# A gap of 192 bytes behind each 8192-byte row of the weights in memory

### What does this kernel compute?

```python
for l in range(DEPTH):
    h = _rmsnorm(x, norm_mix[l])
    z = h @ w_in[l]                      # 1024 x 1280: q, k, v, pool channels
    ...                                  # windowed attention a, multi-scale pooling m
    x = x + jnp.concatenate([a, m], axis=-1) @ w_o[l]        # 1024 x 1024
    h = _rmsnorm(x, norm_ffn[l])
    x = x + (jax.nn.silu(h @ w_gate[l]) * (h @ w_up[l])) @ w_down[l]   # 1024 x 2816, 2816 x 1024
return _rmsnorm(x, norm_final)
```

### What does the change do?

The host lays 48 float32 of zeros (192 bytes) behind each row of 2048 in the four weight arrays. The arrays handed to the chip have rows 8384 bytes apart instead of 8192. The kernel's DMAs are issued by the same lines: `source[:, part]` picks the first 2048 columns (or a part of them) of each of the 128 rows, and `parts` and `piece_parts` are as before.

```diff
 PIECE = 2048
+
+GAP = 48
...
+def spaced(pieces):
+    return np.concatenate([pieces, np.zeros(pieces.shape[:-1] + (GAP,), pieces.dtype)], axis=-1)
...
-        "w_in": w_in_pieces, "w_o": w_o_pieces, "w_gu": w_gu_pieces, "w_dn": w_dn_pieces,
+        "w_in": spaced(w_in_pieces), "w_o": spaced(w_o_pieces), "w_gu": spaced(w_gu_pieces), "w_dn": spaced(w_dn_pieces),
```

### Where does the old version spend its time?

How to read it: one execution, slowest core, us unless ns; L and a number is a source line. 1 busy time by engine, 2 the same in 40 slices (tenths; PEclk the granted TensorE clock), 3 DMA queues, 4 the chain that set the end, 5 groups by cost and what they waited for, 6 DMA issues and landing times.

```text
span 282.3 us, 3295 instructions; the slowest of 8 cores (279.4 to 282.6 us)
## 1 busy us (share of the span) xinstructions
PE 249.1 (88%) x1348; PEld 162.8 (58%) x1348; DVE 128.7 (46%) x157; ACT 113.4 (40%) x166; POOL 10.6 (4%) x27
## 2 busy tenths in 40 slices
PE   0699998899999999999999999987999766865993
PEld 0434566446888888888888647425666433433442
DVE  0509107559799999998986310312111110000001
ACT  2301318468878787877674200633111100020002
POOL 2009200000000000000000000000000000000000
PEclk9999999999999999999999999999999999999998
DMA  6999999999999999999999999999999999999941
GB/s 157 295 330 329 348 326 346 326 342 333 342 322 344 333 337 342 335 348 319 349 335 339 346 326 337 337 342 341 329 340 339 333 352 330 344 339 319 345 138 37
DMA packets 13326, 90.01 MB, mean 319 GB/s; under 512 B 1504, under 2 KB 1664, under 8 KB 2816
## 3 DMA queue, kind: packets, MB, share of 16 engines
q1 hardware_dynamic: 13040, 89.53, 94.4%
q10 hardware_dynamic: 272, 0.28, 0.4%
HBM read 89.54 MB, written 0.26 MB: 318 GB/s over the span
## 4 chain that ended last, share of the span: by engine, by line
PE 65%; DMA 27%; DVE 4%; ACT 3%; issue 1%; SPq 0%; ACTq 0%
PE banks L832 21%; DMA late<-in_w_gu 12%; DMA raw<-in_w_dn 12%; PE banks L860 10%; PE banks L804 7%; PE banks L824 5%; PE banks L816 4%; DMA tabs<-in_tabs 3%; PE banks L881 3%; PE banks L851 2%; PE banks L808 2%; PE banks L891 2%; DVE w_lo L590 2%; PE banks L907 1%; PE banks L997 1%; PE banks L964 1%
## 5 line engine op out<-in xcount | busy, mean ns | idle before, releaser
L590 DVE TENSOR_TENSOR w_lo<-raw,w_hi 128x2048 fp32r<-128x2048 f32 x33 | 74.8, 2287 | 8.4 <-ACT w_hi L397 8.4
L397 ACT ACTIVATE w_hi<-raw 128x2048 fp32r<-128x2048 f32 x33 | 63.2, 1919 | 11.0 <-PE banks L860 4.6
L824 PE MATMUL banks<-late,x_own 128*64 128x256 f32 x208 | 24.2, 383 | 3.9 <-DMA late<-in_w_gu 3.1
L832 PE MATMUL banks<-w_hi,x_hi 128*128 128x512 f32 x88 | 24.6, 401 | 0.2 <-ACT x_hi L461 0.2
L824 PE MATMUL banks<-raw,x_own 128*64 128x256 f32 x176 | 21.0, 384 | 4.1 <-DMA raw<-in_w_gu 4.1
L832 PE MATMUL banks<-w_hi,x_lo 128*128 128x512 f32 x88 | 23.6, 390 | 0.0
L832 PE MATMUL banks<-w_lo,x_hi 128*128 128x512 f32 x88 | 23.6, 390 | 0.0
L769 DVE SCALAR_TENSOR_TENSOR work<-banks,rstd,work 128x128 f32<-128x128 f32 x11 | 3.9, 351 | 41.1 <-ACT work L521 41.1
L824 PEld LDWEIGHTS banks<-late,x_own 128*64 128x64 f32 x208 | 14.2, 137 | 12.0 <-DMA late<-in_w_gu 4.2
L521 ACT ACTIVATE work<-banks,rstd 128x128 f32<-128x128 f32 x11 | 4.0, 368 | 41.4 <-PE banks L824 41.3
L891 PE MATMUL banks<-late,act_own 128*64 128x256 f32 x112 | 13.6, 385 | 6.3 <-DMA late<-in_w_dn 6.3
(11 more groups left out here) (190 smaller groups left out, 276.0 us busy)
## 6 DMA issues: line engine op xcount, KB each, us to landing
raw<-in_w_gu SPq DMA_DIRECT2D x31, 1024.0 KB, 10.8
raw<-in_w_dn SPq DMA_DIRECT2D x13, 1024.0 KB, 13.7
late<-in_w_gu SPq DMA_DIRECT2D x13, 1024.0 KB, 33.3
late<-in_w_dn SPq DMA_DIRECT2D x7, 1024.0 KB, 34.8
raw<-in_w_in SPq DMA_DIRECT2D x6, 1024.0 KB, 14.1
late<-in_w_in SPq DMA_DIRECT2D x4, 1024.0 KB, 12.4
late<-in_w_o SPq DMA_DIRECT2D x4, 1024.0 KB, 10.7
raw<-in_w_o SPq DMA_DIRECT2D x4, 1024.0 KB, 17.4
```

The source lines that it names most:

```text
L397: a.activation(w_hi[:, place(n), :], piece(n), ACT.Copy).then_inc(hi_ready, 1)
L590: v.tensor_tensor(w_lo[:, place(n), :], piece(n), w_hi[:, place(n), :].bitcast(F32), ALU.subtract).then_inc(lo_ready, 1)
L824: mm = pe.matmul(into[h * CH:(h + 1) * CH, 0:HALF], x_own[:, k0 + k, 0:CH], piece(n)[:, k * BANK + h * HALF:k * BANK + (h + 1) * HALF], st ...
L832: mm = pe.matmul(into, left[:, k, :], right[:, place(n), (k - k0) * BANK:(k - k0 + 1) * BANK], start=start and k == 0, stop=stop and k == ...
```

### What were the times without the change?

| | us |
|---|---|
| median of 2 runs | 286.5 (285.91 to 287.09) |
| the profiled execution's own time | 284.77 |
| span of its slowest core (core 5) | 282.6 |
| PE busy in the span | 249.1 (88%) |
| DVE / ACT busy | 128.7 / 113.4 |
| memory read by the core | 89.54 MB |

### What was predicted before the run?

The prediction took the stream of weights to bound the kernel and summed 286.5 + 0, with up to 1 us for rows starting off a boundary, to 286.5 us, range 279 to 292.

### Faster or slower?

The edit cost 0.58% of the run time.

The changed kernel took 287.31 us in the median of 30 runs, the kernel before 285.62 us in 29 runs. The ratio is 1.0058, with a 95% interval of 1.004 to 1.0076: slower by 0.6%, or 1.7 us. The forecast was no change, 286.5 us in a range of 279 to 292. All ratios here are taken from the fast runs alone, so they need not equal the quotient of the two medians beside them.

A forecast was written before the change was run, and what follows sets the result against it.

The forecast's parts named there:

- the weight stream bounds the kernel: Whole kernel: DMA engines never idle from 5 us; 90.01 MB at about 335 GB/s take 268.7 of 282.6 us.
- no byte and no packet is added: Weight queue: the change removes no byte, descriptor or wait; rows stay single 8192-byte reads, 13,040 packets stay; 0 us.
- rows a power of two apart do not make the streams collide: Weight stream: 331 to 342 GB/s on all cores looks like a shared ceiling, not collisions on one bank; 0 us.
- The rival with a faster kernel: Weight loads: equal spacing costs rate; at 352 GB/s throughout, 12 us come through, to 274.5 us; over 2% faster 0.18.
- the term for starts off a boundary: Weight rows: those starting off a boundary touch one more unit of memory, up to 1 us.
- The rival with a slower kernel: Weight rows: odd starts cost 3% of the rate, 8 us more, to 294.5 us; over 2% slower 0.16.

### Why the forecast of no change was wrong

The cause of the measured 0.6% is that three of four weight rows start off a multiple of 256 bytes. With the gap made 256 bytes instead of 192, and nothing else, the kernel ran at 0.9976 of the time before (0.9953 to 0.9999) where the change ran at 1.0058 (1.004 to 1.0076). The difference is 0.8%, about 2.3 us of 285.6 (1.5 to 3.2 by the two intervals). Of these the kernel lost 1.7 us against the kernel before, as the gap of 256 bytes was itself 0.24% or 0.7 us faster than no gap. That small gain is barely clear of noise, the rate of the stream does not show it (335.8 GB/s with that gap, 336.8 before), and its cause is open.

- That the weight stream bounds the kernel was right. The DMA engines are busy throughout, the mean rate from 15 to 255 us went from 336.8 to 333.4 GB/s (1.0% down), and the time followed: the last weight packet ended 1.6 us later in the mean over the cores (275.8 against 274.2 us), nearly the whole of the measured 1.7.
- That no byte and no packet is added was right: 13,040 packets and 89.53 MB on the weight queue in both. With equal packets and equal bytes only the rate could move, and it did.
- That rows a power of two apart do not make the streams collide was right, or nearly. The rival with a faster kernel, 274.5 us, took the best 7 us slice (352 GB/s) as the rate that the old spacing withheld. Aligned gaps of 256 and 4096 bytes brought 0.24% and 0.35% (0.9965, interval 0.9937 to 0.9992), 1 us or less. The slices scatter by several per cent in every kernel here and are no measure of a rate that could be held.
- The step that failed is the term for starts off a boundary. The prediction set it at "up to 1 us" and then left it at nothing in the sum (286.5 + 0). It measured 2.3 us, and so the kernel became slower where no change was forecast. That the time still fell inside the range is owed to the range's width of 13 us. No row of the kernel before could price it, as all its rows start on a boundary. The rival with a slower kernel, 3% of the rate and 8 us, had the right mechanism and too large a size for this layout (the rate fell by 1.0%). Its size fits another layout: with no gap and each array shifted by 64 or by 192 bytes the kernel took 295.32 and 294.55 us against 285.28 (1.0333 and 1.0329).
- It is the start's distance from a multiple of 256 bytes and not the crossing of larger boundaries: shifted by 256 bytes, every row crosses one 4096-byte boundary more than before, and the time stays (1.0007, interval 0.9984 to 1.0031).

The Trainium skill, page "DMA: Bandwidth & Descriptors", section "How a descriptor splits into AXI transactions", says that each transaction of a read has to start at a multiple of 256 bytes, so that a descriptor that starts elsewhere fetches from the boundary below. The runs agree on the boundary: 256 bytes of gap or shift cost nothing, 64 and 192 do. By the page's counting an estimate would be 2 beats more on 256 for a shift of 64 bytes (0.8%) and 6 more for a shift of 192 (2.3%). The measured ratios are 1.0333 and 1.0329, so here the size doesn't follow the beats, and the measurement decides. Counted in transactions, a row off the boundary takes 33 in place of 32 by the same section, whatever its distance; the estimate is 3.1%, near both shifts. But it would be 3.1% as well with a gap of 256 bytes and a shift of 192, which cost 0.9%, and 2.3% for three rows of four in the change, which cost 0.8%. Neither count gives the size in every layout. Nor does every packet take longer: the median is 309 ns in the kernels before and after and in both shifts. The cost shows in the slow packets (90th percentile 606 ns before, 621 after), and in the shifts also between packets, where DMA was busy for 0.96 to 0.98 of the time.

The same page, section "Latency and other measured facts", tells of rows at large powers of two apart that copy slowly, of padding by 4 KiB that cured it, and of padding by 192 bytes that did not. At this kernel's 8192 bytes there is little to cure: 4096 bytes of gap brought 0.35%, and 192 bytes cost 0.6%.

What stays open: why the same starts cost 3.3% when rows lie back to back and 0.8% to 0.9% when a gap lies between them (a gap of 256 bytes together with a shift of 192 took 282.97 us against 281.43, 1.0063). That neighbouring rows share a stretch of 256 bytes only when they lie back to back would fit, and is not tested. Also whether a multiple of 128 would do; no run had rows at multiples of 128 alone.

### What carries over to other kernels?

If a stream from memory bounds the kernel, pad rows only by amounts that keep every row's start on a multiple of 256 bytes; the padding's alignment was worth 0.8% here, and an aligned gap in place of none at most 0.2% to 0.4%, hardly clear of noise. Before an address pattern is repaired, compare the stream's steady rate over a long window and all cores. A best slice of a few microseconds says nothing of a rate that could be held. A term that no row can price deserves a width in the range on its own side, and not a zero in the sum.

### What was not expected of the hardware?

- A shift of all weights by 64 bytes, which changes neither spacing, nor bytes, nor packets, cost 3.3% (295.32 against 285.28 us), as much as one of 192 bytes. Its stream ran at 325 GB/s over all cores from 15 to 255 us, with the DMA engines idle for 0.04 of that time, though the mean packet was shorter than before (386.3 against 388.7 ns).
- The same misaligned starts cost only about a quarter of that once a gap of 256 bytes lies between the rows (1.0063 against 0.9976, on two chips).
- The median 8192-byte packet takes 309 ns in every one of these kernels, and the mean 384 to 394 ns: about a third of the packets take longer than the median, and those of 600 ns and more (10% to 11%) hold over half of the excess.
